# The first unit's beginning of the recurrence in the filler of differential attention

## Chip, cores and metric

One core of a Trainium2 chip. Times are device microseconds of one execution of the whole kernel, taken on the device. Engines: PE is TensorE, DVE VectorE, ACT ScalarE, POOL GpSimd, SP the sync engine, which issues nearly all DMAs here.

## The reference, cut to what matters

Two blocks of two layers each work on 512 latent tokens; the second block also carries 256 context tokens. In each layer of the second block (`l` = 0 and 1) a mixer computes four things from one projection: a gated linear recurrence with 4 heads of 128 in both directions, differential attention with 4 heads, a Fourier mix, and then the joint output projection.

```python
def gla_chunkwise(q, k, v, log_f, s0):
    # S_t = diag(f_t) S_{t-1} + k_t^T v_t ; o_t = q_t S_t   (per head)
...
def hgrn2_scan(q, v, z, lb, s0, reverse):
    f = lb + (1.0 - lb) * jax.nn.sigmoid(z.astype(jnp.float32))
    k = split_heads(1.0 - f, HG_HEADS)
    log_f = split_heads(jnp.log(f), HG_HEADS)
...
def diff_softmax_attend(q, keys, vals, lam):
    s = jnp.einsum('bqhmd,bkhmd->bhmqk', q, keys).astype(jnp.float32) * (DA_QK ** -0.5)
    p = jax.nn.softmax(s, axis=-1)
    w = p[:, :, 0] - lam * p[:, :, 1]
    return jnp.einsum('bhqk,bkhv->bqhv', w.astype(vals.dtype), vals)
```

In layer 0 both the latent and the context tokens are queries, in layer 1 only the latent ones.

## The kernel before

**One plan, five programs.** `order_of_work` yields lists of steps. All steps stand in one plan, and each engine's program runs through the plan and executes its own part of every step (`TENSOR`, `VECTOR`, `SCALAR`, `GPSIMD`, `SYNC` map a step to its function). So the order in which steps are yielded is the order of every engine's queue, and semaphores carry the rest. `Mark` notes where each engine stands, and `past(name)` is an event that waits until all four engines have passed it.

**Projections.** A weight slab is loaded by SP into one of two raw buffers, split by ACT (`w_hi`) and POOL (`w_lo`, L546), and used in three products a row (L708 to L710). `Prepare(n + 1)` goes out when slab `n` is taken. For f, q, b and g of one head a slab has 128 columns and gives two pieces, a half of the rows each; f and b always cover both sides (512 and 256 tokens: 24 products a piece), q and g both sides in layer 0 and the latent side in layer 1 (12 products). v has one slab for two heads and six pieces, one for each tile of 128 tokens. The gate steps (`GateExp`, `GateClip`, `GateLog`, `GateDone`) of a projection follow one piece apart. q and g hold their PSUM banks until `GateDone`.

**The mixer of the second block** is in `second_layer`. After the Fourier mix comes `Mark("turned")`, the inputs of differential attention (`inputs`, L3495 to L3497), and then the attention with the recurrence's first projections woven in. `weave(main, filler, steps)` yields a piece of attention, adds `steps` to what is owed, and yields one filler piece for each whole unit owed; what is left of the filler follows at the end. In layer 0 attention has 24 pairs and 26 steps, in layer 1 16 pairs and 18 steps. Pairs of latent queries are long (768 keys), those of context queries short (256 keys): in layer 0 steps 1 to 8 start long, 9 to 12 short, 13 to 20 long, 21 to 24 short pairs; the last two steps only finish. A step has the scores of its pair (L2541, TensorE), maxima (L2562, DVE), exponentials (ACT), the mix with the second map (ACT, L2605 DVE), the turn (L2614) of the pair before, and, every second step, the value products (L2628) of two pairs. After the last pair of each chunk and side comes a norm (`SubNorm`, L2660, L2669).

```python
    yield from weave(attention, rec.project(0), 14 / (24 if sides == 2 else 16))
    yield [Mark(tag + "attended")]
    attended = [past(tag + "attended")]
```

**The recurrence.** A unit is a head and a direction (`(0, 0)` first). `begin` makes its keys (`Keys`, POOL, L3029), clips f (`Floor`, DVE, L3038), takes logarithms (`Logs`, ACT), sums them along the tokens (`LogSums`, DVE scan, L3054), forms products within a token (`SamePairs`, TensorE, L3069), masks them (`SameMasked`, DVE, L3081), takes the keys' logarithm (`LogKeys`, ACT) and joins it (`KeySums`, DVE, L3099). Seven levels follow, each with `LevelDecays` (POOL L3117, DVE L3127, ACT), `LevelQueries` (DVE L3145), `LevelPairs` (TensorE L3165) and `LevelMasked` or `LevelFar`. `run` starts with `set_up` (which places buffers in memory that attention used, so all of them wait for `attended`, and has SP load the masks with L3009), then the beginning of unit (0, 0) with `MakeMasks` (two memsets of score buffers, L3019, and the cast of the masks to bytes, L3020) in it, and then the pipeline of levels; the next unit's beginning and the next head's projections f and q are its filler from the first step on.

Of the kernel before, what the change touches and what calls it, by code (L numbers as in the profile page):

```python
# [10 lines left out]
U8 = mybir.dt.uint8  # L11
# [300 lines left out]
def small(k, name, shape, dtype=F32):  # L312
# [10 lines left out]
    "gate_soft", "gate_clip", "gate_ready", "gla_masks", "gla_keys", "gla_floor", "gla_log",  # L323
# [2358 lines left out]
MakeMasks = namedtuple("MakeMasks", "m")  # L2682
# [33 lines left out]
class Recurrent:  # L2716
# [66 lines left out]

    def set_up(self, after):
        k, l, at = self.k, self.l, AT_WORK + 54
        self.gla = k.nc.alloc_sbuf_tensor_at(f"b{l}_gla", [P, 2, SMALL + 1, BLOCK], U8, offset=ARENA + (at + 21) * 1024)
        self.wide = place(k, f"b{l}_gla_wide", AT_WORK + 39, [2, SMALL + 1, BLOCK])
        self.near = [place(k, f"b{l}_near{i}", at + 21.5 + 0.75 * i, [ST + CT, BLOCK]) for i in range(2)]
        buffers = [place(k, f"b{l}_u{i}", at + 3 * i + (2 if i >= 7 else 0), [T2]) for i in range(10)]
        self.keys, self.scores = buffers[0:3], buffers[3:5]  # L2790
        self.keys_free, self.scores_free = [after] * 3, [after] * 2
        self.ex = [(b, after) for b in buffers[5:10]]
        self.near_free = [after] * 2
        self.start = after
        return [LoadMasks(self, after)]

    def begin(self, hc, d):
# [6 lines left out]
        u.f, u.keys, u.scores, u.near = u.buffers["fb"[d]], self.keys[n % 3], self.scores[d], self.near[n % 2]  # L2804
        u.n, u.keys_free, u.scores_free = n % 3, self.keys_free[n % 3], self.scores_free[d]
# [10 lines left out]
    def decays(self, item):  # L2816
        (hc, d), lv = item
        self.work[item], after = self.ex.pop(0)
        return [LevelDecays(self, self.units[hc, d], lv, self.work[item], after)]
# [75 lines left out]
    def run(self, beside, after):  # L2895
# [4 lines left out]
        first = [front + back for front, back in self.begin(0, 0)]  # L2900
        yield first[0] + first[1] + first[2] + [MakeMasks(self)] + first[3] + first[4]
        self.free[1] = {n: after + [(k.on["gla_masks"], self.l)] for n in self.free[1]}
        self.v_free[3] = after
# [108 lines left out]
def vector_make_masks(k, dve, st):  # L3012
    m = st.m
    dve.wait_ge(k.loads["gla_in"].sem, 16 * (m.l + 1))
    for sem, value in reached(k, m.start):
        dve.wait_ge(sem, value)
    on = k.on["gla_masks"]
    for scores in m.scores:
        k.nc.vector.memset(scores[:], 0.0).then_inc(on.sem, on.mark(dve, m.l))  # L3019
    k.nc.vector.tensor_copy(m.gla[:], m.wide[:]).then_inc(on.sem, on.mark(dve, m.l))  # L3020
# [847 lines left out]
```

## Time and profile before

| | |
|---|---|
| median of 3 runs | 3940.16 us (3934.35 to 3940.51) |
| the profiled execution | 3928.91 us, span 3927.6 us |
| granted TensorE clock, mean over the span | 0.949 |
| TensorE (PE) busy | 3580.3 us, 91% |
| DVE, ACT, POOL busy | 37%, 37%, 35% |
| attention of layer 0 | 1803 to 1982 us of the span |
| attention of layer 1 | 3091 to 3221 us of the span |

In the windows that are quoted below, a row is a stretch of the span in microseconds, its length, the busy time and number of instructions (or events) of each engine, the mean granted clock of TensorE as a share of 2.4 GHz, and the DMA engines' share and rate. In the timeline a row has start, length, engine, line, operation, output and inputs, and in brackets how long the engine stood idle before it and what ended that. In the groups by line the durations are minimum, median and maximum in nanoseconds.

### The profile page before, as it was taken

To read this page: it belongs to the slowest core of one execution; us is meant where nothing else is said; L and a number is where in the kernel's file an instruction comes from. 1 tells how busy PE (TensorE), PEld (TensorE's weight loads), DVE (VectorE), ACT (ScalarE), POOL (GpSimd) and SP (SyncE) were. 2 spreads that over 40 slices of the span, in tenths; PEclk is the share of its full clock that TensorE was granted. 3 is DMA by queue.
4 is the path that set the end of the run, shared out by engine and by line. 5 is a ranking of instruction groups with operands and counts; after the bars stand their busy time and mean duration, and the time that the engine had idled before them with its cause. 6 is when DMAs were issued, how large, how long until landed. Compare 5 with 4: busy or idle time off the path is not lost.

```text
span 3927.6 us, 58887 instructions
## 1 busy us (share of the span) xinstructions
PE 3580.3 (91%) x24258; PEld 2968.2 (76%) x24258; DVE 1463.1 (37%) x2838; ACT 1445.4 (37%) x2532; POOL 1374.4 (35%) x1196
## 2 busy tenths in 40 slices
PE   8989999999989999988789878999997878779999
PEld 7867888897767888866567677888885667677887
DVE  3424432234334422343455754111124346642113
ACT  4345333234344422333444443212123345543222
POOL 3312444444224444411044332322322215434443
PEclk9999999999989999988889889999998989889999
DMA  3133222222232232210022421212121101112231
GB/s 119 58 113 108 97 97 87 96 91 71 86 129 97 78 106 97 86 61 28 6 84 76 143 96 33 73 57 67 62 65 39 55 14 50 44 55 80 92 96 65
DMA packets 308621, 300.17 MB, mean 76 GB/s; under 512 B 6730, under 2 KB 306052, under 8 KB 308100
## 3 DMA queue, kind: packets, MB, share of 16 engines
q1 hardware_dynamic: 307876, 296.15, 23.5%
q8 instruction: 194, 3.18, 0.3%
q14 instruction: 71, 0.58, 0.1%
q10 hardware_dynamic: 480, 0.26, 0.0%
HBM read 292.19 MB, written 2.10 MB: 75 GB/s over the span
## 4 chain that ended last, share of the span: by engine, by line
PE 72%; DVE 8%; ACT 8%; POOL 5%; issue 3%; DMA 3%; SPq 1%; DVEq 0%; ACTq 0%; POOLq 0%
PE banks L708 21%; PE banks L710 20%; PE banks L709 20%; POOL w_lo L546 4%; ACT b_p L186 1%; ACT w_hi L186 1%; PE banks L2541 1%; ACT b_u L186 1%; ACT a_t L186 1%; DMA w_raw<-w_in 1%; ACT banks L186 1%; PE banks L1452 1%; PE banks L2355 1%; PE banks L1584 1%; DVE b_total L874 1%
## 5 line engine op out<-in xcount | busy, mean ns | idle before, releaser
L546 POOL TENSOR_TENSOR w_lo<-w_raw,w_hi 128x512 fp32r<-128x512 f32 (+1 forms) x912 | 1099.1, 1236 | 2085.3 <-ACT w_hi L186 2085.3
L708 PE MATMUL banks<-b_h,w_hi 128*128 128x512 f32 (+1 forms) x1728 | 623.5, 361 | 10.1 <-DVE b_h L2209 6.3
L709 PE MATMUL banks<-b_h,w_hi 128*128 128x512 f32 (+1 forms) x1728 | 610.1, 353 | 0.0
L710 PE MATMUL banks<-b_h,w_lo 128*128 128x512 f32 (+1 forms) x1728 | 606.7, 351 | 0.0
L186 ACT ACTIVATE w_hi<-w_raw 128x1024 fp32r<-128x1024 f32 (+1 forms) x472 | 420.7, 940 | 361.7 <-PE banks L710 279.4
L708 PE MATMUL banks<-a_h,w_hi 128*128 128x512 f32 (+1 forms) x1312 | 513.2, 391 | 5.8 <-POOL w_lo L546 5.8
L710 PE MATMUL banks<-a_h,w_lo 128*128 128x512 f32 (+1 forms) x1312 | 501.6, 382 | 0.0
L709 PE MATMUL banks<-a_h,w_hi 128*128 128x512 f32 (+1 forms) x1312 | 499.4, 381 | 0.0
L708 PEld LDWEIGHTS banks<-b_h,w_hi 128*128 128x128 f32 x1728 | 333.4, 193 | 64.5 <-ACT b_h L186 13.5
L710 PEld LDWEIGHTS banks<-b_h,w_lo 128*128 128x128 f32 x1728 | 333.8, 193 | 47.5
L709 PEld LDWEIGHTS banks<-b_h,w_hi 128*128 128x128 f32 x1728 | 333.7, 193 | 46.9 <-issue 1.6
L708 PEld LDWEIGHTS banks<-a_h,w_hi 128*128 128x128 f32 x1312 | 249.4, 190 | 71.1 <-issue 20.1
L710 PEld LDWEIGHTS banks<-a_h,w_lo 128*128 128x128 f32 x1312 | 249.3, 190 | 53.8
L709 PEld LDWEIGHTS banks<-a_h,w_hi 128*128 128x128 f32 x1312 | 249.9, 190 | 48.0
L186 ACT ACTIVATE b_u<-b_u 128x768 f32<-128x768 f32 (+1 forms) x140 | 101.5, 732 | 206.9 <-POOL b_u L3117 113.9
L708 PE MATMUL banks<-b_hidden,w_hi 128*128 128x512 f32 (+1 forms) x504 | 171.9, 341 | 1.8 <-DVE b_hidden L3439 1.8
L709 PE MATMUL banks<-b_hidden,w_hi 128*128 128x512 f32 (+1 forms) x504 | 171.3, 340 | 0.0
L710 PE MATMUL banks<-b_hidden,w_lo 128*128 128x512 f32 (+1 forms) x504 | 170.6, 339 | 0.0
L708 PE MATMUL banks<-a_hidden,w_hi 128*128 128x512 f32 (+1 forms) x352 | 129.9, 369 | 1.1 <-DVE a_hidden L1797 1.1
L1757 DVE TENSOR_TENSOR x<-x,banks 128x256 f32<-128x256 f32 (+1 forms) x96 | 48.8, 508 | 217.6 <-PE banks L710 217.6
L710 PE MATMUL banks<-a_hidden,w_lo 128*128 128x512 f32 (+1 forms) x352 | 127.9, 363 | 0.0
L709 PE MATMUL banks<-a_hidden,w_hi 128*128 128x512 f32 (+1 forms) x352 | 127.3, 362 | 0.0
(348 smaller groups left out, 6551.9 us busy)
## 6 DMA issues: line engine op xcount, KB each, us to landing
w_raw<-w_in SPq DMA_DIRECT2D x52, 1024.0 KB, 5.1
w_raw<-w_mod SPq DMA_DIRECT2D x48, 1024.0 KB, 5.2
w_raw<-w_up SPq DMA_DIRECT2D x44, 1024.0 KB, 5.1
w_raw<-w_ffn_in SPq DMA_DIRECT2D x40, 1024.0 KB, 5.1
w_raw<-w_down SPq DMA_DIRECT2D x16, 1024.0 KB, 5.2
w_raw<-w_in SPq DMA_DIRECT2D x32, 512.0 KB, 3.7
w_raw<-w_ffn_out SPq DMA_DIRECT2D x16, 768.0 KB, 4.7
w_raw<-w_ffn_out SPq DMA_DIRECT2D x16, 640.0 KB, 4.4
```

The source lines that it names most:

```text
L186: return self.engine.activation(out, in_, func, **kw)
L546: pool.engine.tensor_tensor(slab.home[1][:, flat], k.raw[slab.n % 2][:, flat], slab.home[0][:, flat].bitcast(F32), ALU.subtract).then_inc( ...
L708: nc.tensor.matmul(out, w_hi, x_hi, start=first, stop=False)
L709: nc.tensor.matmul(out, w_hi, x_lo, start=False, stop=False)
L710: return nc.tensor.matmul(out, w_lo, x_hi, start=False, stop=last)
L874: k.nc.vector.tensor_tensor(total, total, nm.room.squares, ALU.add).then_inc(on.sem, on.mark(dve, (nm.name, n)))
L1452: done = k.nc.tensor.matmul(k.bank[use.bank][:, j * n:(j + 1) * n], m.qk[rows, 2 * st.g + j, st.i * P:(st.i + 1) * P], m.qk[rows, 6 + 2 * ...
L1584: done = k.nc.tensor.matmul(k.bank[use.bank][HD * j:HD * j + HD, i * P:(i + 1) * P], col, k.ident[:], start=True, stop=True)
L1757: k.nc.vector.tensor_tensor(st.dst, st.dst, st.src, ALU.add).then_inc(k.drained[use.bank].sem, k.drained[use.bank].mark(dve, use.empty))
L2355: done = k.nc.tensor.matmul(k.bank[use.bank][:, 0:width], m.half[:, st.i0 + i, st.c, s, :], st.mat[:, s, i, :], start=i + s == 0, stop=i = ...
L2541: k.nc.tensor.matmul(k.bank[use.bank][:, 0:b - a], m.dq[at:at + 32, st.c, st.i * P:(st.i + 1) * P], m.dk[at:at + 32, st.c, a:b], start=Tru ...
```

## The change

The load and the cast of the masks stand ahead of attention, and the beginning of unit (0, 0) is a part of attention's filler, between the projections f, q and b, v, g of head 0. The first key buffer, the first block buffer (`near`) and the masks have places that attention doesn't use; they wait for `turned` only. The other buffers of `set_up` keep waiting for `attended`; clearing the two score buffers is a step of its own there (`ZeroScores`), with its own semaphore. `Unit` gets its score buffer when its first level starts. The rate is 19/24 (19/16) in place of 14/24 (14/16).

```diff
-MakeMasks = namedtuple("MakeMasks", "m")
+MakeMasks = namedtuple("MakeMasks", "m after")
+ZeroScores = namedtuple("ZeroScores", "m after")
@@ class Recurrent
+    def masks(self, after):
+
+        k, l, at = self.k, self.l, AT_WORK + 54
+        self.gla = k.nc.alloc_sbuf_tensor_at(f"b{l}_gla", [P, 2, SMALL + 1, BLOCK], U8, offset=ARENA + (at + 35) * 1024)
+        self.wide = place(k, f"b{l}_gla_wide", at + 35.5, [2, SMALL + 1, BLOCK])
+        self.near = [place(k, f"b{l}_near{i}", at + 22 - i, [ST + CT, BLOCK]) for i in range(2)]
+        self.keys = [place(k, f"b{l}_keys{i}", at + kb, [T2]) for i, kb in enumerate((29, 0, 3))]
+        self.keys_free, self.near_free = [after, None, None], [after, None]
+        return [LoadMasks(self, after), MakeMasks(self, after)]
+
     def set_up(self, after):
         k, l, at = self.k, self.l, AT_WORK + 54
-        self.gla = k.nc.alloc_sbuf_tensor_at(f"b{l}_gla", [P, 2, SMALL + 1, BLOCK], U8, offset=ARENA + (at + 21) * 1024)
-        self.wide = place(k, f"b{l}_gla_wide", AT_WORK + 39, [2, SMALL + 1, BLOCK])
-        self.near = [place(k, f"b{l}_near{i}", at + 21.5 + 0.75 * i, [ST + CT, BLOCK]) for i in range(2)]
-        buffers = [place(k, f"b{l}_u{i}", at + 3 * i + (2 if i >= 7 else 0), [T2]) for i in range(10)]
-        self.keys, self.scores = buffers[0:3], buffers[3:5]
-        self.keys_free, self.scores_free = [after] * 3, [after] * 2
-        self.ex = [(b, after) for b in buffers[5:10]]
-        self.near_free = [after] * 2
-        self.start = after
-        return [LoadMasks(self, after)]
+        buffers = [place(k, f"b{l}_u{i}", at + kb, [T2]) for i, kb in enumerate((9, 12, 6, 15, 18, 23, 26))]
+        self.scores, self.ex = buffers[0:2], [(b, after) for b in buffers[2:7]]
+        self.keys_free[1:] = [after] * 2
+        self.near_free = [after if events is None else events for events in self.near_free]
+        self.scores_free = [[(k.on["gla_zero"], l)]] * 2
+        self.free[1] = {n: after for n in self.free[1]}
+        self.v_free[3] = self.start = after
+        return [ZeroScores(self, after)]
@@ begin
-        u.f, u.keys, u.scores, u.near = u.buffers["fb"[d]], self.keys[n % 3], self.scores[d], self.near[n % 2]
-        u.n, u.keys_free, u.scores_free = n % 3, self.keys_free[n % 3], self.scores_free[d]
+        u.f, u.keys, u.scores, u.near = u.buffers["fb"[d]], self.keys[n % 3], None, self.near[n % 2]
+        u.n, u.keys_free, u.scores_free = n % 3, self.keys_free[n % 3], None
@@ decays
+        if lv == 0:
+            u = self.units[hc, d]
+            u.scores, u.scores_free = self.scores[d], self.scores_free[d]
@@ run
         yield self.set_up(after)
-        first = [front + back for front, back in self.begin(0, 0)]
-        yield first[0] + first[1] + first[2] + [MakeMasks(self)] + first[3] + first[4]
-        self.free[1] = {n: after + [(k.on["gla_masks"], self.l)] for n in self.free[1]}
-        self.v_free[3] = after
@@ vector_make_masks
+def vector_zero_scores(k, dve, st):
+    m, on = st.m, k.on["gla_zero"]
+    for sem, value in reached(k, st.after):
+        dve.wait_ge(sem, value)
     for scores in m.scores:
         k.nc.vector.memset(scores[:], 0.0).then_inc(on.sem, on.mark(dve, m.l))
-    k.nc.vector.tensor_copy(m.gla[:], m.wide[:]).then_inc(on.sem, on.mark(dve, m.l))
@@ vector_level_far
-    dve.wait_ge(k.on["gla_masks"].sem, k.on["gla_masks"].at(m.l))
@@ scalar_near_spread
-    act.wait_ge(k.on["gla_masks"].sem, k.on["gla_masks"].at(m.l))
@@ second_layer
     yield from inputs
-    yield from weave(attention, rec.project(0), 14 / (24 if sides == 2 else 16))
+    beginning = ([step for part in parts for step in part] for parts in rec.begin(0, 0))
+    yield rec.masks(turned)
+    first = chain_of([rec.project(0, "fq"), beginning, rec.project(0, "bvg")])
+    yield from weave(attention, first, 19 / (24 if sides == 2 else 16))
     yield [Mark(tag + "attended")]
```

## Rows read from the trace of the kernel before

**Rows 1.** The page, part 1: busy time of an engine.
```profile
PE 3580.3 (91%) x24258; PEld 2968.2 (76%) x24258; DVE 1463.1 (37%) x2838; ACT 1445.4 (37%) x2532; POOL 1374.4 (35%) x1196
```

**Rows 2.** Timeline of TensorE at the two handovers: the first unit's SamePairs.
```profile
1988.34 0.87 PE L3069 MATMUL banks<-b_r_q,b_u 128*32 128x32 f32 x48 [6.30 <-POOL b_u L3029]
...
3226.85 0.65 PE L3069 MATMUL banks<-b_r_q,b_u 128*32 128x32 f32 x32 [5.67 <-POOL b_u L3029]
```

**Rows 3.** Windows of layer 0, from the first attention scores to the first LevelPairs.
```profile
1803.05:1859.22 56.17, 44.82 (x275) 33.38 (x275) 28.24 (x48) 28.37 (x55) 5.89 (x8) 0.85 0.09 29
1859.22:1887.50 28.28, 22.06 (x136) 17.22 (x135) 11.70 (x31) 16.15 (x38) 5.36 (x5) 0.88 0.07 19
1887.50:1946.16 58.66, 43.42 (x287) 32.16 (x287) 29.64 (x53) 28.43 (x59) 2.81 (x4) 0.80 0.00 1
1946.16:1982.04 35.88, 25.76 (x146) 20.19 (x146) 10.25 (x32) 12.02 (x33) 2.79 (x4) 0.81 0.00 0
1982.04:1988.34 6.30, 0.00 (x0) 0.00 (x1) 2.06 (x4) 3.39 (x6) 0.89 (x2) 0.76 0.03 6
1988.34:1999.17 10.83, 10.83 (x97) 9.27 (x97) 7.66 (x11) 3.56 (x5) 3.01 (x3) 0.82 0.55 163
```

**Rows 4.** Windows of layer 1: steps 1 and 2, 3 to 16, the rest, the handover.
```profile
3091.42:3104.82 13.40, 8.08 (x46) 6.50 (x46) 6.70 (x11) 6.97 (x13) 1.85 (x3) 0.87 0.00 0
3104.82:3215.83 111.01, 93.74 (x631) 71.38 (x631) 56.63 (x100) 59.25 (x116) 15.44 (x18) 0.91 0.06 20
3215.83:3221.18 5.35, 3.48 (x33) 2.19 (x31) 0.85 (x2) 1.12 (x2) 0.00 (x0) 1.00 0.00 0
3221.18:3226.85 5.67, 0.00 (x0) 0.00 (x0) 1.78 (x3) 3.06 (x5) 0.88 (x2) 0.78 0.03 4
3226.85:3237.79 10.94, 10.94 (x80) 9.34 (x81) 7.20 (x11) 3.35 (x5) 3.40 (x4) 0.80 0.40 114
```

**Rows 5.** Groups by line of what moves or stays at the handover.
```profile
L3029 POOL TENSOR_SCALAR b_u<-b_r_f x8: 831/838/1132, 1987.5 to 3382.5; 128x768 f32<-128x768 f32 x8
L3038 DVE TENSOR_SCALAR b_r_f<-b_r_f x8: 548/829/1529, 1988.4 to 3387.5; 128x768 f32<-128x768 f32 x8
L3054 DVE TENSOR_TENSOR_SCAN b_r_f<-resets,b_r_f x8: 1736/1758/1826, 1990.4 to 3392.7; 128x768 f32<-128x768 bf16 x8
L3081 DVE TENSOR_TENSOR b_near<-banks,b_gla x16: 275/316/358, 1994.0 to 3422.2; 128x192 f32<-128x192 f32 x8, 128x128 f32<-128x128 f32 x8
L3099 DVE TENSOR_TENSOR b_u<-b_u,b_r_f x8: 949/958/1041, 1994.3 to 3406.6; 128x768 f32<-128x768 f32 x8
L3019 DVE MEMSET b_u<- x4: 698/698/698, 1992.3 to 3231.6; 128x768 f32 x4
L3117 POOL TENSOR_TENSOR b_u<-b_r_f,b_u x56: 619/881/2306, 1995.3 to 3422.0; 128x384 f32<-128x384 f32 x28, 128x256 f32<-128x256 f32 x28
```

**Rows 6.** Waits of SP's own queue, 1985 to 2060: total, times, longest.
```profile
SPq L168 <- ACT b_r_g L186: 114.9, 1, 114.9
```

**Rows 7.** Windows of a bare step, a filled one, a cold stretch; then single pieces.
```profile
1905.10:1909.86 4.76, 2.37 (x16) 1.35 (x15) 2.33 (x4) 2.02 (x5) 0.00 (x0) 1.00 0.00 0
3171.53:3176.67 5.14, 5.14 (x39) 4.20 (x38) 2.61 (x5) 2.40 (x6) 0.00 (x0) 1.00 0.00 0
3156.45:3171.53 15.08, 12.95 (x65) 9.25 (x65) 5.69 (x9) 7.92 (x14) 0.00 (x0) 0.56 0.01 1
...
1931.51:1934.54 3.03, 3.03 (x28) 2.90 (x26) 1.81 (x4) 1.71 (x4) 0.00 (x0) 1.00 0.02 5
1950.55:1955.39 4.84, 4.84 (x27) 4.71 (x25) 1.42 (x6) 0.89 (x2) 0.00 (x0) 0.58 0.02 3
1966.36:1973.16 6.80, 6.80 (x26) 5.67 (x24) 1.21 (x5) 1.82 (x4) 2.79 (x4) 0.61 0.00 0
1974.58:1978.90 4.32, 4.32 (x26) 3.77 (x26) 1.38 (x5) 1.54 (x6) 0.00 (x0) 1.00 0.00 0
```

**Rows 8.** Waits within 1803 to 1999: total, times, longest, in us.
```profile
PE banks L2541 <- ACT b_p L186: 11.4, 5, 2.4
```

More of the change, by code:

```diff
@@ L322 @@
     "rope_sin", "rope_cos", "rope_sum", "diff_max", "diff_over", "diff_minus", "diff_probs", "diff_mixed", "sub_square", "sub_normed",
-    "gate_soft", "gate_clip", "gate_ready", "gla_masks", "gla_keys", "gla_floor", "gla_log",
+    "gate_soft", "gate_clip", "gate_ready", "gla_masks", "gla_zero", "gla_keys", "gla_floor", "gla_log",
     "gla_sums", "gla_log_key", "gla_key_sums", "gla_gap_key", "gla_gap_query", "gla_decay", "gla_query", "gla_tile",
@@ L3012, in vector_make_masks @@
 def vector_make_masks(k, dve, st):
-    m = st.m
+    m, on = st.m, k.on["gla_masks"]
     dve.wait_ge(k.loads["gla_in"].sem, 16 * (m.l + 1))
-    for sem, value in reached(k, m.start):
+    for sem, value in reached(k, st.after):
         dve.wait_ge(sem, value)
-    on = k.on["gla_masks"]
+    k.nc.vector.tensor_copy(m.gla[:], m.wide[:]).then_inc(on.sem, on.mark(dve, m.l))
+def vector_zero_scores(k, dve, st):
+    m, on = st.m, k.on["gla_zero"]
+    for sem, value in reached(k, st.after):
+        dve.wait_ge(sem, value)
     for scores in m.scores:
         k.nc.vector.memset(scores[:], 0.0).then_inc(on.sem, on.mark(dve, m.l))
-    k.nc.vector.tensor_copy(m.gla[:], m.wide[:]).then_inc(on.sem, on.mark(dve, m.l))
 def gpsimd_keys(k, pool, st):
@@ L3719 @@
     MakeMasks: vector_make_masks,
+    ZeroScores: vector_zero_scores,
     Floor: vector_floor,
```

## Prediction

> **What bounds the kernel now.** I read the page first: TensorE is busy 91% of the span [rows 1]. So only stretches where TensorE stands still or waits on a chain can give time. The timeline of TensorE shows two such places, one in each of the two passes of the second block (l = 0 and l = 1): the handover from differential attention to the recurrence. There the 48 (32) small products of SamePairs, L3069, start only after 6.30 us and 5.67 us of idling that POOL's Keys (L3029) end [rows 2]. The windows of both passes then show what stands around the handover. For l = 0 attention takes 179.0 us (the first four windows of [rows 3]) with TensorE busy 136.1, so it idles 43 us more in small gaps; the idle handover is the fifth window; the sixth, 10.83 us, holds SamePairs and the two halves of the next head's f projection, after which the first LevelPairs starts. For l = 1 attention takes 129.8 us, then 5.67 idle and 10.94 of the same work [rows 4]. The granted clock is 0.80 to 0.88 in attention, that is, parts of it at 1.2 GHz.
>
> **What the plan does, piece by piece.** A filler piece follows an attention step when the owed rate reaches 1. Before, the filler had 14 pieces with projection work (f1 f2 q1 q2 b1 b2 v0 to v5 g1 g2) and then the gate of g; the rate 14/24 put g2 after step 24 of 26 (14/16: after step 16 of 18). Afterwards f and q come first, the steps of the beginning follow, and b, v, g come last, at 19/24 and 19/16. Counting the sums out for l = 0: f1, f2, q1, q2 after steps 2, 3, 4, 6 (before: 2, 4, 6, 7); gates and Keys after 7 to 9, Floor 11, Logs with LogSums and SamePairs 12, LogKeys with SameMasked 13, KeySums 14; b1 b2 v0 v1 after 16 to 19, v2 v3 v4 after 21 to 23, v5 after 25, g1 after 26, and g2 with the gate of g behind everything. For l = 1: f1 f2 q1 q2 after 1 to 4, no projection after 5 to 10, b1 and b2 both after 11, v0 to v3 after 12 to 15, v4 and v5 after 16, g1 after 17, g2 after 18.
>
> **The moved instructions.** POOL Keys 0.84, DVE Floor (0.55 to 1.53, median 0.83), the scan 1.76, SameMasked 0.32, KeySums 0.96 [rows 5]: DVE 3.6 us a pass with Floor at 0.55. TensorE's SamePairs, 0.87 and 0.65 [rows 2], and ACT's two Ln move too; the Ln fall where ACT waits for DVE's maxima, and cost nothing, or one of them a step (under 2 us in all) if that wait is gone. Keys cost POOL nothing: between two slabs it idles there. At the handover Floor ran beside the second unit's Keys on POOL; in the filler POOL has nothing beside it. The Trainium skill (SBUF, State Buffer; Who interferes with whom) says that a tensor_scalar can lock the port pair that VectorE shares with GpSimd, so that one blocks the other; by it Floor costs 0.55, by the median 0.83, a difference of 0.6 us in all. In bare steps DVE works half the time (2.33 of 4.76 us, [rows 7]) but in a chain with ACT, so I charge the 3.6 us in full; the bounds are 0 and 3.6. The two memsets (0.70 each, [rows 5]) stay at the handover as ZeroScores. POOL's second Keys and first LevelDecays (0.84 and 0.88 or more [rows 5]) run beside them; they are longer than the memsets and DVE's own LevelDecays, or shorter by under 0.3: nothing. The masks' load leaves the place where it held SP's queue for 114.9 us [rows 6] and stands ahead of the attention; the next weight slab and the modulation slab behind it can be issued sooner. The cover is long before and after: nothing. SP can issue it while the dv tokens are projected, long before DVE reaches MakeMasks, so DVE won't wait with the first maxima behind it; if it did, that would cost a landing, some 3 us once a pass, which the upper end holds. The cast itself falls while TensorE forms the first scores. The moved tile buffers, and the waits that fall away with them, cost nothing by themselves.
>
> **Sum for l = 0.** Steps 1 to 8: the same four pieces; 0. Steps 9 to 12 (short keys, 28.28 us, TensorE 22.06, [rows 3]) lose b1, b2 and v0. A two-sided half costs 4.32 at full and 6.80 at mostly half clock, a v piece 3.03 or 4.84 [rows 7]; I take 5.6 twice and 3.0. That leaves 7.9 of TensorE and 6.2 of idling; SamePairs 0.9, Floor and the scan 2.3, and 2 of waits that the pieces covered make 19.3: -9. Steps 13 to 20 (58.66) get two b for two v (+2.6) and SameMasked and KeySums (+1.3), but their pieces stand behind one another, where a long step took 5.14 at full clock instead of a bare 4.76 [rows 7], so that the alternation of cold and warm ends: -4; together 0. Steps 21 to 26 (35.88) have v2 to v5 for v5, g1, g2: 4.84 + 3 x 3.03 = 13.9 for 16.0: -2. The handover was 6.30 + 10.83 = 17.1; now g1, g2, f1, f2 of the next head run without a gap: 6.80 + 3 x 4.32 = 19.8: +2.6. Behind g2 stand the gate of g, then Keys, LevelDecays, an exponential and LevelQueries, before LevelPairs can start. The gate takes 6.30 less Keys' 0.84 and a hop, 5.2 [rows 2, 5], and 0.8 less without the norm's logarithm ahead of it on ACT; with Keys 0.84, LevelDecays 0.9 to 1.4 and some 1.8 for the last two I get 8.4, and the two halves cover 8.6: just hidden. l = 0: **-8.4 us**.
>
> **Sum for l = 1.** The first two steps (13.40, TensorE 8.08) have 5.3 us of waiting that f1 alone can't fill, since it stands behind it; f1 after step 1 fills it and f2 takes its old place: 13.0, -0.4. Steps 3 to 16 (111.0) lose f2, g1, g2, some 11.3 of TensorE, of which over half was hidden (a filled long step 5.14, a bare one 4.76); with the 3.6 of DVE, six bare steps and two double pieces I get 108.7: -2.3. The last two steps (5.35) get g1, partly under waits: +2.4. The handover was 16.6; now g2, which has two thirds of the columns (2.9 to 4.5; I take 3.9), and two halves of 4.4: 12.7, -3.9. l = 1: **-4.2 us**.
>
> Together -12.6. The profiled execution took 3928.91 (span 3927.6) and lies 11.25 below the median 3940.16; a difference of this size carries over, so the forecast stands against the median: 3940.16 - 12.6, **3928 us**. What a measurement of this kernel can tell from no change is about 0.2%, 7.9 us. Bounds of the unknown: the idling that bare steps show without a piece, 0 to 3 us a stretch; the clock in them (below); the share of the hidden work, which moves each pass by 3 us.
>
> **Rivals.** (1) *The cover was worth as much as the gap.* The gap is 12.0 us in both passes [rows 2]; if the g pieces that leave were three quarters hidden, and the DVE operations cost all their 7.2, then steps 9 to 12 give 6 instead of 9 and l = 1 gives 1 instead of 4.2: -6.4 and a little more for uneven pieces, 3935. For it: filled odd steps cost 0.4 us more than bare ones. Against: the short steps, whose PE share is 78%, hide little. Chance 0.27.
> (2) *The bare steps go cold*, which ends slower. Thirteen long steps have no projection after the change (with the short ones, nine steps in a row for l = 0 and six for l = 1), where TensorE has little to do. The row at clock 0.56 [rows 7] is such a stretch: one even step with a norm and a v piece, and 15.08 us. A bare odd step holds 2.37 us of TensorE at full clock [rows 7], an even one with its value products about 4 (my estimate), 3.2 in the mean. At half clock that doubles; with half of the growth under the chain of DVE and ACT a step costs 1.7 us more: 13 x 1.7 = 22, so +9.5 after the gain, 3950. It decides from 12.6 / 1.7, more than seven of the thirteen, on. For it: clock 0.80 to 0.85 even with pieces between. Against: bare steps 4.76 stood at 1.00. Chance 0.11. The Trainium skill (TensorE: Matmul & The Clock Gate; HAM oscillation — how this bites in real kernels) says that gaps between bursts of products drop the array to half clock. The rows after the gap agree, at 0.82 and 0.80 [rows 3, 4]; by it the closed handover also gives back some 3.0 us of slow products, a sum of -15.6, and the opened stretches lead to this rival.
> (3) *More is freed.* q holds two PSUM banks from step 4 to 9 instead of 6 to 14, so score products wait less (five waits of about 2.3 us end with ACT's exponentials now [rows 8]), and the handover's following work runs warm: if three of the five are gone, and the products after the gap run at full clock (10.83 and 10.94 less SamePairs, 1.5, and four halves of 4.32, so 3.0): -12.6 - 6.9 - 3.0, 3918. Chance 0.12.
> (4) *It doesn't do what it says*: the idle stretch stays, because LevelPairs wait for the gate of g, Keys and LevelDecays. Worked out above: 8.6 against 8.6. A hop too many costs 1 us a pass, no more. It is in the range, not a case of its own.
>
> **Numbers.** The forecast case 0.50, rivals 0.27, 0.11, 0.12. Faster by over 0.2% (below 3932.3): 0.9 of the first, all of (3), a fifth of (1): 0.62. Slower by over 0.2% needs (2) nearly whole: 0.09. Within: 0.29. The range runs from (3) with 4 us to spare to (2) in its half: 3914 to 3943.
>
> **What would show it.** Right: no idling of 5 to 6 us before L3069 at the handover, SamePairs within attention, the last attention product followed at once by 96 (60) products of w_in; the distance from the first attention score to the first LevelPairs 196.1 us now, 188 after, and 146.4 now, 142 after; steps 9 to 12 about 19 us. Wrong: steps 5 to 15 at a granted clock under 0.75 and bare long steps of 6.5 us and more (rival 2), steps 9 to 12 over 22 (rival 1), or idling before L3165 after the handover (rival 4).

## The result and the profile after

The changed kernel takes **3913.75 us** (median of 4 runs, 3911.91 to 3918.01) where the kernel before took 3939.04 in the same call: ratio 0.9939 [0.9922, 0.9957]. Five more runs in a later call gave 3917.53 against 3934.88: 0.9953 [0.9939, 0.9966]. So the medians differ by 17 to 25 us where 12.6 had been worked out; the first median lies 0.25 us below the forecast range, the second inside it. The profiled execution is the one of 3911.91 us, span 3910.6, that is 17.0 us less span than before.

Part 1 of the page of the changed kernel, to be held against [rows 1]: TensorE's busy time has not moved, so what went is idling.

```profile
PE 3581.8 (92%) x24258; PEld 2964.5 (76%) x24258; DVE 1456.0 (37%) x2839; ACT 1446.0 (37%) x2531; POOL 1376.6 (35%) x1196
```

The timeline of TensorE of the changed kernel at the two handovers answers to [rows 2]. The idling that Keys ended is gone; what stands there now is the first LevelPairs (L3178), after 0.75 us of idling in layer 0 and none in layer 1.

```profile
1990.35 0.62 PE L3178 MATMUL banks<-b_u 128*32 128x32 f32 x48 [0.75 <-DVE b_u L3158]
...
3222.16 0.46 PE L3178 MATMUL banks<-b_u 128*32 128x32 f32 x32
```

The windows of the changed kernel, cut at the same steps as [rows 3] (five rows, since the idle stretch is no longer one of its own):

```profile
1804.23:1861.63 57.40, 44.82 (x275) 33.65 (x275) 29.52 (x51) 29.16 (x57) 6.97 (x9) 0.85 0.09 28
1861.63:1880.42 18.79, 13.04 (x112) 8.03 (x111) 9.98 (x27) 11.15 (x29) 0.00 (x0) 0.63 0.00 1
1880.42:1935.65 55.23, 48.09 (x294) 33.54 (x287) 31.74 (x54) 33.29 (x64) 7.79 (x8) 0.75 0.07 20
1935.65:1972.65 37.00, 25.16 (x171) 21.36 (x172) 11.21 (x35) 11.77 (x33) 0.00 (x0) 0.86 0.00 1
1972.65:1990.35 17.70, 16.95 (x97) 14.55 (x97) 4.98 (x11) 6.14 (x11) 5.90 (x7) 1.00 0.18 61
```

and those that answer to [rows 4] (steps 1 and 2, 3 to 16, the last two, the handover):

```profile
3081.50:3093.95 12.45, 12.45 (x71) 9.52 (x71) 6.55 (x12) 6.98 (x13) 3.10 (x4) 1.00 0.13 41
3093.95:3203.53 109.58, 88.67 (x615) 66.22 (x615) 59.72 (x105) 59.36 (x114) 11.58 (x13) 0.84 0.07 20
3203.53:3210.95 7.42, 6.21 (x47) 4.66 (x46) 0.85 (x2) 2.50 (x6) 2.80 (x4) 1.00 0.18 51
3210.95:3222.16 11.21, 11.21 (x61) 9.42 (x60) 5.32 (x9) 4.87 (x8) 3.68 (x4) 1.00 0.05 14
```

From the first attention score to the first LevelPairs: layer 0 went from 196.1 to 186.1 us, layer 1 from 146.4 to 140.7. The rest of the span (before, between and behind the two intervals) lost 1.3 us. Read the clock column against the length: steps 9 to 12 stand at 0.63, lower than any row of [rows 3, 4], and are the stretch that got shorter by most.

In the table, "attention" runs from the first score to the last product of the last norm, "handover" from there to the first LevelPairs, both read from one profiled execution of each kernel. The last two columns are the median of the timed runs and the ratio to the kernel before as timed in the same call; e0 to e3, then e4, e5, e6 and e8, then e9 to e11 were timed in three different calls. One execution each of e4, of e11 and of the kernel before took 11.8 to 15.3 ms, in a slow state, and is left out.

| kernel | attention 0 | handover 0 | attention 1 | handover 1 | median us | ratio |
|---|---|---|---|---|---|---|
| before | 178.99 | 17.13 | 129.76 | 16.61 | 3934 to 3939 | 1 |
| changed | 168.42 | 17.70 | 129.46 | 11.20 | 3913.75 | 0.9939 [0.9922, 0.9957] |
| e0 changed, again | 170.91 | 17.71 | 129.47 | 11.20 | 3917.53 | 0.9953 [0.9939, 0.9966] |
| e1 layout alone | 178.47 | 14.10 | 125.66 | 12.62 | 3924.88 | 0.9972 [0.9961, 0.9983] |
| e8 e1, Keys wait | 178.94 | 17.14 | 125.60 | 16.89 | 3929.28 | 0.9990 [0.9977, 1.0003] |
| e5 move in layer 0 only | 168.34 | 17.70 | 129.92 | 12.63 | 3918.22 | 0.9963 [0.9949, 0.9978] |
| e4 steps ride on pieces | 175.73 | 17.69 | 136.34 | 11.22 | 3929.38 | 0.9994 [0.9980, 1.0008] |
| e6 VectorE work doubled | 171.47 | 17.69 | 132.48 | 11.20 | 3922.20 | 0.9976 [0.9966, 0.9987] |
| e2 rate 14 | 161.06 | 31.88 | 116.28 | 28.24 | 3925.85 | 0.9976 [0.9965, 0.9987] |
| e3 rate 23 | 173.57 | 10.34 | 135.91 | 9.01 | 3912.35 | 0.9938 [0.9925, 0.9952] |
| e9 23 and 19 | 173.22 | 10.35 | 128.92 | 11.20 | 3908.91 | 0.9931 [0.9916, 0.9946] |
| e10 e9, zeros late | 173.57 | 10.35 | 129.31 | 11.20 | 3908.78 | 0.9933 [0.9920, 0.9945] |
| e11 warmed | 171.26 | 17.69 | 131.20 | 11.20 | 3930.54 | 0.9989 [0.9977, 1.0001] |

### The profile page after: what moved, and what is told of

Same layout as the page of the kernel before. It is cut to its first block and busy times, and to the rows that moved or that the text cites. A ratio compares the mean times of both kernels' runs of the same rounds, so it can differ in the third digit from the quotient of the medians.

```text
span 3910.6 us, 58877 instructions
## 1 busy us (share of the span) xinstructions
PE 3581.8 (92%) x24258; PEld 2964.5 (76%) x24258; DVE 1456.0 (37%) x2839; ACT 1446.0 (37%) x2531; POOL 1376.6 (35%) x1196
## 5 line engine op out<-in xcount | busy, mean ns | idle before, releaser
L708 PEld LDWEIGHTS banks<-a_h,w_hi 128*128 128x128 f32 x1312 | 249.5, 190 | 74.0 <-issue 19.8
```

The source lines that it names most:

```text
L708: nc.tensor.matmul(out, w_hi, x_hi, start=first, stop=False)
```

## The experiments

**e0: the changed kernel again**, to have the noise of interval and median.

> The changed kernel once more, for the size of its gain. The two profiles differ by 17.0 us (of which 15.7 lie between the first attention scores and the first LevelPairs of both passes), the medians by 25. If 17 is the gain, the ratio comes out at 0.9957; if the runs without a profile hold another 8 us, at 0.9936.

The intervals came out at 188.6 and 140.7; steps of the same instructions differ by 2.5 us in layer 0 and by 0.01 in layer 1 between two executions. A difference under 3 us in layer 0 says nothing by itself. Nearly all of the 2.5 us lie in steps 21 to 26, which took 39.32 us at a mean clock of 0.78 where the window of the changed kernel above has 37.00 at 0.86. TensorE's busy time in them differs by just as much, 27.49 against 25.16 us. The rest of the span is no quieter: e0's whole span is only 7.4 us shorter than before (3920.2 against 3927.6), although its two intervals are 13.2 us shorter.

```profile
1940.72:1980.04 39.32, 27.49 (x171) 23.69 (x172) 11.19 (x35) 11.82 (x33) 0.00 (x0) 0.78 0.00 1
```

**e1: the tile buffers alone.** The beginning goes back to the handover; the separate places of keys, masks and block buffer, the early masks and the separate zeroing stay.

```diff
-    beginning = ([step for part in parts for step in part] for parts in rec.begin(0, 0))
-    first = chain_of([rec.project(0, "fq"), beginning, rec.project(0, "bvg")])
-    yield from weave(attention, first, 19 / (24 if sides == 2 else 16))
+    first = rec.project(0)
+    yield from weave(attention, first, 14 / (24 if sides == 2 else 16))
@@ run
-        yield self.set_up(after)
+        zero = self.set_up(after)
+        first = [front + back for front, back in self.begin(0, 0)]
+        yield first[0] + first[1] + first[2] + zero + first[3] + first[4]
```

> Only the buffers, the early load and cast of the masks and the separate clearing of the scores; the beginning of the first unit stays at the handover and the rate stays 14/24. Theory (the gain is the closed handover): 0 to 2 us faster than before, the idle stretches of 6.3 and 5.7 us before the first SamePairs stay. Rival (the masks' load in SP's queue or the buffers brought part of it): 8 us or more faster.

Nothing to 2 us of gain was expected here and 10 were measured (3924.88 against 3934.88), about half of the whole gain, without the move. The timeline of TensorE in this kernel shows SamePairs (L3084) directly behind the norm's products, where before TensorE stood idle for 6.30 us between the two; the wait is now ahead of LevelPairs (L3180), 4.87 us for the decays and queries. POOL's timeline shows why: Keys of the first unit run at 1976.83, eleven microseconds before attention ends at 1987.75.

```profile
1987.05 0.70 PE L2660 MATMUL banks<-b_dt,pair_c 128*128 128x256 f32 x2 [0.88 <-ACT b_dt L186]
1987.68 0.63 PE L3084 MATMUL banks<-b_r_q,b_keys 128*32 128x32 f32 x48
...
2001.85 0.87 PE L3180 MATMUL banks<-b_u 128*32 128x32 f32 x48 [4.87 <-DVE b_u L3160]
```

```profile
1976.83 0.84 POOL L3044 TENSOR_SCALAR b_keys<-b_r_f 128x768 f32<-128x768 f32 x1
```

**e8: e1 with one wait given back.** All three key buffers wait for the end of attention, as before; everything else of e1 stays.

```diff
-        self.keys_free[1:] = [after] * 2
+        self.keys_free = [after] * 3
```

> The kernel with the buffers, early masks and the beginning at the handover, but the first key buffer waits for the end of attention again. There the first SamePairs followed the norm at once and the handovers took 14.1 and 12.6 us, where before they took 17.1 and 16.6. Theory (POOL's Keys, free to run when the gate of f is done, is what that kernel gains): SamePairs wait 5.5 to 6.5 us again and the handovers take 16.5 to 17 and 16 us. Rival (the earlier masks and SP's queue bring it): the handovers stay at 14.1 and 12.6.

The handovers return to 17.14 and 16.89, and the timeline to the picture of [rows 2]. So of the whole layout it is **the freed key buffer** that shortens the handover, by 3.0 and 4.3 us (e1 against e8); against the kernel before in its own call each median is lower by 10.0 and 5.0 us. What e8 has left of the layout (early masks, separate zeros, other places) has a ratio of 0.9990 [0.9977, 1.0003]: no difference that could be told.

The windows of the four handovers (e8's two, then e1's two) split the 3.0 and 4.3 us. About half is idling of TensorE that went (6.28 to 4.87 and 5.68 to 3.56 us); the other half is TensorE's own work, 10.86 to 9.23 and 11.21 to 9.06 us for the same products, at a mean clock of 0.97 and 1.00 where 0.80 stood.

```profile
1983.14:2000.28 17.14, 10.86 (x96) 9.31 (x96) 9.44 (x14) 6.94 (x11) 4.33 (x5) 0.80 0.01 2
3218.35:3235.24 16.89, 11.21 (x80) 9.58 (x80) 8.61 (x13) 6.41 (x10) 4.96 (x6) 0.80 0.00 0
1987.75:2001.85 14.10, 9.23 (x97) 7.90 (x97) 7.93 (x13) 6.64 (x11) 2.38 (x3) 0.97 0.01 2
3222.69:3235.31 12.62, 9.06 (x80) 7.73 (x81) 7.31 (x12) 5.98 (x10) 1.88 (x2) 1.00 0.00 0
```

The timeline of TensorE in e8:

```profile
1982.44 0.70 PE L2660 MATMUL banks<-b_dt,pair_c 128*128 128x256 f32 x2 [0.88 <-ACT b_dt L186]
1989.42 0.87 PE L3084 MATMUL banks<-b_r_q,b_keys 128*32 128x32 f32 x48 [6.28 <-POOL b_keys L3044]
...
3224.03 0.66 PE L3084 MATMUL banks<-b_r_q,b_keys 128*32 128x32 f32 x32 [5.68 <-POOL b_keys L3044]
```

**e5: the move in layer 0 only**, layer 1 as in e1.

```diff
-    first = chain_of([rec.project(0, "fq"), beginning, rec.project(0, "bvg")])
-    yield from weave(attention, first, 19 / (24 if sides == 2 else 16))
+    first = chain_of([rec.project(0, "fq"), beginning, rec.project(0, "bvg")]) if l == 0 else rec.project(0)
+    yield from weave(attention, first, 19 / 24 if l == 0 else 14 / 16)
```

`run` begins unit (0, 0) of layer 1 as e1 does.

> The beginning is moved into the filler for l = 0 alone; for l = 1 only the buffers and the early masks are changed, at 14/16. The distances from first attention score to first LevelPairs in the profiles were 186.1 and 140.7 us in the changed kernel, 192.6 and 138.3 with the buffers alone. Theory (the move pays where half of the steps are short and costs where all are long): 186 to 189 and 138 to 139, so 2 us faster than the changed kernel. Rival (138.3 was a lucky state of the clock, before it was 146.4 with the same order in attention): 142 for l = 1, 1 to 2 us slower than the changed kernel.

Layer 0 agrees with the changed kernel to 0.1 us. In layer 1 the rival came true, not the theory: the interval took 142.55, which is 1.9 more than with the move, but e1, with the same order of instructions there, took 138.28, 2.4 less. The difference is all in attention: 129.92 against 125.66, and the kernel before and e8, again in that order, took 129.76 and 125.60. In e1 the granted clock of this stretch was 0.95, in the kernel before 0.91 ([rows 4] with the row below). So **what the move gives in layer 1 lies between a gain of 1.9 and a loss of 2.4 us** and goes with which of two courses the clock takes. By the ratios (e5 0.9963, e0 0.9953, with overlapping intervals) no difference can be told. The same holds for the comparison with the kernel before: layer 1's interval is 5.7 us shorter than in its profile, but only 1.8 us shorter than in e8's (142.49), which does there what the kernel before does and took the faster course.

The window of e1 over attention of layer 1:

```profile
3097.03:3222.69 125.66, 101.22 (x715) 77.02 (x719) 64.21 (x114) 67.33 (x131) 18.10 (x21) 0.95 0.09 26
```

The two courses differ in two places only. The step that stands in [rows 7] with 15.08 us at clock 0.56 took 12.56 at 0.74 in e1 (first row below), and the end of attention, from the last pair's scores, took 15.77 at 0.89 in the kernel before (second row) and 14.21 at 1.00 in e1 (third row); e5 has 15.14 and 15.78, e8 has 12.57 and 14.21. Together that is 4.1 us, and TensorE's busy time in the two places differs by 4.1 us too. There products at half clock do lengthen attention by what they take more.

```profile
3162.04:3174.60 12.56, 10.43 (x64) 7.48 (x64) 5.29 (x9) 6.78 (x12) 0.00 (x0) 0.74 0.07 21
3205.41:3221.18 15.77, 11.56 (x83) 8.42 (x82) 5.80 (x11) 6.27 (x12) 3.06 (x4) 0.89 0.00 0
3208.48:3222.69 14.21, 10.00 (x90) 7.15 (x93) 5.80 (x11) 6.28 (x12) 3.87 (x5) 1.00 0.13 38
```

**e4: no bare steps.** The beginning's steps are added to projection pieces from the eighth on, at 12.4/24 and 12.5/16, so that projections are spread evenly again.

```diff
-    first = chain_of([rec.project(0, "fq"), beginning, rec.project(0, "bvg")])
-    yield from weave(attention, first, 19 / (24 if sides == 2 else 16))
+    first = beside_pieces(rec.project(0), beginning, 8)
+    yield from weave(attention, first, 12.4 / 24 if sides == 2 else 12.5 / 16)
@@
+def beside_pieces(pieces, others, first):
+    n = 0
+    for piece in pieces:
+        if not isinstance(piece, Tail):
+            n += 1
+            if n >= first:
+                piece = piece + next(others, [])
+        yield piece
+    for one in others:
+        yield one
```

> The steps of the beginning ride on the filler pieces from the eighth on (with v1 to v5) instead of standing between q and b, and the rate is 12.4/24 and 12.5/16, so that g1 follows the last step as in the changed kernel and no long run of steps is without projection. Theory that bare steps at half clock cost (granted clock 0.63 in steps 9 to 12 and 0.75 in 13 to 20 of the changed kernel): 4 us or more faster than the changed kernel, clock over 0.8 in attention. Rival (the bare steps pay, because short steps hide nothing): for l = 0 steps 9 to 12 take 27 us again and the pass is 3 to 6 us longer, for l = 1 up to 3 us shorter.

The handovers are those of the changed kernel to 0.02 us, and the attentions are 5 to 7 and 7 us longer: the whole gain is gone (0.9994). So the theory that the bare steps' low clock costs more than 4 us is out; the rival had layer 0 right, but expected layer 1 to be up to 3 us shorter. The windows of this kernel, steps 9 to 12 and 13 to 20:

```profile
1866.14:1888.90 22.76, 17.93 (x111) 13.31 (x110) 9.21 (x27) 12.93 (x32) 4.98 (x4) 0.93 0.08 23
1888.90:1950.24 61.34, 46.37 (x336) 34.69 (x335) 33.28 (x61) 31.13 (x61) 3.90 (x5) 0.78 0.03 9
```

Steps 9 to 12 at clock 0.93 take 22.76 us, at 0.63 in the changed kernel 18.79. These two rows don't hold the same work, since two pieces fall into them in e4 and none in the changed kernel. The whole attention does: in layer 1 both kernels have the same products there, TensorE is busy for 106.4 us in e4 and 107.3 in the changed kernel, and e4 takes 6.9 us longer, so all of it is idling. Here gathering the projections behind a bare stretch pays and evenness doesn't. Two things moved at once, though, the pieces and the beginning's own steps, and no run separates them.

**e11: bare steps kept warm** by five products (128x128 by 128x512) ahead of eight of the filler's steps between q and b, in both layers; their result is not used.

```diff
     first = chain_of([rec.project(0, "fq"), beginning, rec.project(0, "bvg")])
+    first = warmed(rec, first, range(4, 12))
@@
+def warmed(rec, pieces, where):
+    for n, piece in enumerate(pieces):
+        if n in where:
+            use = rec.k.banks.take(0)
+            rec.k.banks.give(use)
+            piece = type(piece)([Warm(rec, use)] + piece)
+        yield piece
@@
+def tensor_warm(k, pe, st):
+    h = st.m.hx.hi
+    wait_drained(k, pe, st.use)
+    for i in range(5):
+        done = k.nc.tensor.matmul(k.bank[st.use.bank][:, 0:S], h[:, 0, 0:P], h[:, 1, 0:S], start=True, stop=True)
+    done.then_inc(k.full[st.use.bank].sem, k.full[st.use.bank].mark(pe, st.use.full))
```

> The changed kernel with five extra products (128x128 by 128x512, float32r, result not used) ahead of eight of the filler's steps, those between the q and the b pieces of both passes: TensorE has something to do in the bare steps. If the low clock there (0.63 in steps 9 to 12, 0.75 in steps 13 to 20) costs time, the clock rises in these windows and the interval gets shorter, by up to 1.7 us a step as rival (2) of the prediction priced it, 5 us or more a pass. If the steps are bound by the chain of VectorE and ScalarE, the products, some 1.1 us at full clock and 2.2 at half, go into idle time: interval within 1.5 us of the changed kernel's 186 to 189 and 140.7, whatever the clock. If TensorE is the bound in spite of its idle time, each pass gets up to 9 us longer.

The windows of this kernel, the first three rows of layer 0, and the group of its added products (shortest, median, longest in ns):

```profile
1801.81:1861.74 59.93, 48.22 (x294) 35.96 (x295) 29.52 (x51) 30.16 (x59) 6.96 (x9) 0.89 0.09 27
1861.74:1882.11 20.37, 15.86 (x132) 10.21 (x131) 11.52 (x30) 11.26 (x30) 0.00 (x0) 0.83 0.00 1
1882.11:1936.48 54.37, 46.99 (x294) 33.32 (x287) 30.22 (x52) 32.02 (x62) 7.79 (x8) 0.78 0.07 20
```

```profile
L3078 PE MATMUL banks<-b_h x40: 387/396/775, 1842.8 to 1880.9; 128*128 128x512 f32 x40
```

The clock of steps 9 to 12 rises from 0.63 to 0.83, and they take 20.37 us, not less than 18.79. (VectorE's scan falls into step 12 here and into step 13 in the changed kernel; steps 9 to 13 together take 24.24 and 24.04 us.) Over layer 0 the interval is 188.95 (186.1 and 188.6 without the products), layer 1 142.4 (140.7). This alone doesn't tell a clock that costs nothing from one whose cost the added products eat up. VectorE's queue does: the windows below run from its mix (L2605) of the ninth pair to that of the eleventh, first in the changed kernel, then here. Eight of the added products start between them.

```profile
1866.79:1877.74 10.95, 7.09 (x40) 4.34 (x38) 5.26 (x15) 5.28 (x14) 0.00 (x0) 0.66 0.00 1
1865.43:1876.51 11.08, 7.31 (x49) 4.28 (x47) 5.25 (x16) 5.28 (x14) 0.00 (x0) 0.93 0.01 2
```

At 0.66 the stretch took 10.95 us and at 0.93 11.08, with TensorE idle for almost 4 us in both. So in these bare short steps the low clock costs nothing that warmth gives back, and the chain of VectorE and ScalarE sets their length. For the long bare steps no run shows it so cleanly. The median, 13 us above e0's (3930.54 against 3917.53, in different calls), is more than the two intervals show (0.3 to 2.8 and 1.7 us); the profiled execution, 3917.59, was the fastest (the others reach up to 3938), and what is longer in the others was not profiled.

**e6: VectorE's moved work doubled.** Six more passes over 128x768 in the beginning of unit (0, 0): one at Floor, three ahead of the scan, two at KeySums; 3.3 us a layer by Floor's 0.55.

```diff
+def again(k, dve, u, ap, sem, n):
+    on = k.on[sem]
+    for i in range(n):
+        k.nc.vector.tensor_scalar(ap, ap, 1.0, None, ALU.mult).then_inc(on.sem, on.mark(dve, (u.id, "again", i)))
+        dve.wait_ge(on.sem, on.at((u.id, "again", i)))
```

> The changed kernel with six more passes over 128x768 on DVE in each pass of the block (0.55 us each by the median of Floor there, 3.3 us; they multiply by 1.0 in place) within Floor, LogSums and KeySums of the moved unit, so DVE's share of it is nearly doubled. The prediction charged the moved DVE work in full: 3.3 us a pass longer. Rival (DVE has room in bare steps): under 1 us a pass.

Layer 1 is 3.0 us longer, layer 0 between 0.5 and 3.0 (189.2 against 188.6 and 186.1), the median 4.7 above e0's (in another call). The steps in which the added passes stand say it more sharply: layer 0's steps 9 to 15 took 42.27 us, against 38.83 and 38.81 in the two profiles of the changed kernel, and layer 1's steps 5 to 10 took 43.55 against 40.51. So VectorE's work in bare steps costs about its own length, 3.4 and 3.0 us for 3.3, and the charge of the prediction was right; what hides it in layer 0's sum is the spread of steps 21 to 26.

**e2 and e3: the rate**, 14 and 23 instead of 19 in both layers.

```diff
-    yield from weave(attention, first, 19 / (24 if sides == 2 else 16))
+    yield from weave(attention, first, 14 / (24 if sides == 2 else 16))
```

> The changed kernel with the old rate 14/24 and 14/16: in both passes v2 to v5, g1 and g2 are left for the end of attention. Theory: a v piece in the filler is hidden by a third to a half, so leaving four more outside costs 1 to 1.5 us each, 4 to 6 us a pass: 8 to 12 us slower than the changed kernel, 5 to 9 us faster than before. Rival (a piece in the filler costs its whole time): no difference from the changed kernel.

> The changed kernel at 23/24 and 23/16: all pieces and the gate of g lie within attention, nothing but the norm ends it. Theory: the handover is then the chain Keys, LevelDecays, exponential, LevelQueries, 4.6 us, under the two halves of the next f (8.6 us): no idling, so the handover falls from 17.7 and 11.2 us to about 9 each, and attention grows by what g1 and g2 aren't hidden, 3 to 8 us a pass: within 4 us of the changed kernel. Rival (the chain after attention stays open without g behind it): 4 to 8 us slower.

At 14 the projections are left over and run behind attention: handovers of 31.9 and 28.2 us, more than attention gets shorter. The median is 8.3 us above e0's, as expected. At 23 the handovers fall to 10.34 and 9.01, and layer 0's interval gains 2.2 to 4.7 us, while layer 1's loses 4.3. Perhaps the pieces have nothing more to fill there; no row here tests that. The median is 5.2 us below e0's.

**e9: 23 in layer 0, 19 in layer 1**, which e3 and the changed kernel point to. **e10** adds the memsets of the score buffers two levels later.

```diff
-    yield from weave(attention, first, 19 / (24 if sides == 2 else 16))
+    yield from weave(attention, first, (23 / 24) if sides == 2 else (19 / 16))
```

```diff
@@ set_up (e10)
-        return [ZeroScores(self, after)]
+        self.zero = [ZeroScores(self, after)]
+        return []
@@ end of a unit's level (e10)
+            if self.zero and lv == 2:
+                yield self.zero
+                self.zero = None
```

> Only the filler's rate for l = 0 is raised, from 19/24 to 23/24; l = 1 keeps 19/16. My theory: the faster rate helps where attention has 26 long steps of which the last carried g1 and left g2 for the handover (interval from the first attention score to the first LevelPairs 183.9 us in the kernel with 23 in both, 186.1 to 188.6 in the changed kernel), and hurts for l = 1 (144.9 against 140.7). Together 183.9 and 140.7, 2 to 5 us less than the changed kernel in the profile, a median of 3909 to 3914. Rival: what the intervals gain at a rate is lost or regained by the granted clock of later steps, so that intervals of two kernels don't combine: then the sum of the two intervals stays at 327 to 329, and the median at 3914 to 3917.

> As the kernel before it in this call, and the two memsets of the score buffers are emitted two levels later, so that they no longer run beside POOL's first LevelDecays. Theory: LevelDecays on POOL falls from 2.20 to about 1.4 us, and the 0.75 us that TensorE idles ahead of the first LevelPairs goes where it is there; with the faster rate the handover is shorter and depends more on that chain, so 0.5 to 1.5 us less in each pass. Rival: POOL's LevelDecays is as long without the memsets, since DVE's own LevelDecays runs beside it: nothing changes, the intervals agree within 0.5 us.

The intervals combine as expected: 183.6 and 140.1. The median, 3908.91, is 5 us below the lower one of the changed kernel, and with e10's 3908.78 the lowest here. The intervals of the ratios overlap (0.9931 [0.9916, 0.9946] against 0.9939 and 0.9953), so this further gain isn't clear of noise. The window of e9's handover in layer 0 has no idling left at all:

```profile
1983.60:1993.95 10.35, 10.35 (x49) 8.76 (x47) 5.27 (x9) 2.78 (x5) 6.13 (x6) 0.80 0.00 1
```

In e10 POOL's LevelDecays (128x384) fell, from 2.21 to 1.17 us. The first row is POOL's timeline in e9, with the two memsets beside it (the second row, VectorE); the third is that of e10, without them:

```profile
1987.04 2.21 POOL L3130 TENSOR_TENSOR b_u<-b_r_f,b_keys 128x384 f32<-128x384 f32 x1
...
1986.29 1.51 DVE L3033 MEMSET b_u<- 128x768 f32 x2 [0.28 <-issue]
```

```profile
1981.09 1.17 POOL L3134 TENSOR_TENSOR b_u<-b_r_f,b_keys 128x384 f32<-128x384 f32 x1
```

A microsecond less on POOL changes no time: the handovers are 10.35 and 11.20 in both, since the products of TensorE cover the chain. So LevelDecays got shorter as the theory had it, and the handover didn't. That the memsets alone caused it is not shown: with them gone VectorE's own LevelDecays came earlier too, so that in e10 nothing on VectorE ran beside POOL's.

## Why the direction was right and the size too small

**The term that was mis-sized** is the handover. The sum took "6.80 + 3 x 4.32 = 19.8" for the four halves of layer 0, one of them at mostly half clock, and 12.7 for layer 1; the profile has 17.70 and 11.20, all at clock 1.00. These 3.5 us are more than the whole difference between the sum and the profile (12.6 against 15.7).

**The step that failed in the mechanism** is the sentence that "the moved tile buffers, and the waits that fall away with them, cost nothing by themselves". They cost nothing, but they bring something: a wait that falls away frees an engine to run ahead. Before, POOL's Keys waited for the end of attention because their buffer lay in attention's space, not because their input was late. In e1 that wait is gone and the handovers are 3.0 and 4.3 us shorter than in e8, where nothing but this wait is back. So the gain is not the price of moving the beginning alone, as the sum had it, but of the move and the freed buffer together. It is no term on top of the sum, because the moved Keys need a free buffer anyway. By the medians of one call the layout with the freed buffer gives 10 us (e1 against before), and the move 7 on top (e0 against e1). In the profiles the move brings 4.0 to 6.5 us in layer 0 (e1's 192.6 against 188.6 and 186.1) and nothing that can be told in layer 1.

**The sum's terms**, forecast against measured (profiled execution of the changed kernel):

| term | forecast | measured |
|---|---|---|
| l = 0, steps 1 to 8 | 0 | +1.2 |
| steps 9 to 12 | -9 | -9.5 |
| steps 13 to 20 | 0 | -3.4 |
| steps 21 to 26 | -2 | +1.1 |
| handover | +2.6 | +0.6 |
| l = 1, steps 1 and 2 | -0.4 | -0.95 |
| steps 3 to 16 | -2.3 | -1.4 |
| last two | +2.4 | +2.1 |
| handover | -3.9 | -5.4 |
| sum | -12.6 | -15.7 |

Steps 9 to 12 came out right in length by luck, by two errors that cancel: TensorE was busy for 13.04 us, not 7.9 and 0.9, because it ran at clock 0.63; the rest shrank from 10.5 to 5.75. It is also the plainest row against rival (2): products at half clock fit into time that VectorE and ScalarE set anyway. The other terms of layer 0 are off by up to 3.4 us each, about what two executions of the same kernel differ by. The handovers are 2.0 and 1.5 us shorter than forecast because all their products ran at full clock, 1.00 in both rows where 0.82 and 0.80 stood [rows 3, 4]. The Trainium skill (TensorE: Matmul & The Clock Gate; HAM oscillation — how this bites in real kernels) says that gaps between bursts drop the array's clock; at the handover the trace agrees, since the rows without a gap are at 1.00; in e9, though, a handover without a gap stood at 0.80, so the gap is not the only thing that sets the clock there. And in the bare steps, where the same rule leads to rival (2) and its 22 us, the clock did drop and no loss followed. The sum that the prediction gave with the closed handover warm was -15.6, and the profile has -15.7; with e0's -13.2 beside it, part of this agreement is luck.

With e0, whose two intervals together are 13.2 us shorter than before, the sum of the intervals was forecast nearly right. But 5.7 us of either sum are layer 1's, which shrink to 1.8 if the kernel before had taken the faster course there, as e8 did. The medians differ by 17 to 25, more than either sum, and no profile shows where the rest lies. The profiled execution of before lay 11 us below its median, so the step "a difference of this size carries over" put the forecast against a median of three runs that later calls gave as 3934 to 3935; against that, 3913.75 to 3917.53 is a gain of 17 to 21.

The wait of the score products in the changed kernel (1804 to 1991; total, times, longest) answers to [rows 8]:

```profile
PE banks L2541 <- ACT b_p L186: 7.8, 4, 2.4
```

**The points one by one.** VectorE's 3.6 us charged in full: e6 bears it out, with 3.4 and 3.0 us for 3.3. Floor took 0.55 us in the filler, and 1.09 us for the second unit at the handover beside POOL, so the shorter of the prediction's two lengths was the right one. The masks' load and the longer SP queue cost nothing that e8 shows. Rival (1) is out: steps 9 to 12 took 18.8, not over 22. Rival (2) is out as a loss of 22 us, though its clock was right: the granted clock fell to 0.63 and 0.75 in steps 9 to 20, e11 raised it and won nothing, and e4 removed the bare steps and lost the gain (0.9994). The sign named for it did appear, since the six bare long steps of layer 1 (5 to 10) took 6.8 us in the mean at clock 0.66. It was a poor sign: the moved VectorE work stands in the same steps and lengthens them too, as e6 shows. Rival (3) comes nearest in the number, 3918 for the measured 3913.75 and 3917.53, with a chance of 0.12, and is half true in its mechanism: the warm handover is there, while score products waited for ScalarE's exponentials 7.8 us, four times, where 11.4 and five stood [rows 8]; two were forecast. Rival (4), that LevelPairs would wait: 0.75 us in layer 0, none in layer 1; the 8.6 us of cover against a chain of 8.4 (8.6 where the rival states it) was about right.

**Open.** Why the granted clock takes two courses in attention of layer 1 with the same order of instructions there (125.6 us in e1 and e8, 129.8 in the kernel before and e5); what of the medians' 17 to 25 us lies outside the two intervals; and where e11's slower executions lose their time.

## What to carry to other kernels

When a change moves a buffer, list which instruction's wait goes with the old place and ask how early that instruction could then run; this can be worth as much as moving the instruction in the plan. Extra work of VectorE in a step that its chain with ScalarE bounds costs about its own length, so count it in full. In this kernel the products were better gathered than spread. If the clock column falls, look at what bounds the stretch before pricing the clock: in the bare short steps a low clock cost nothing (10.95 us at 0.66 against 11.08 at 0.93), while in one filled step and at the end of layer 1's attention the lower clock added as much as TensorE's busy time grew (4.1 us). And compare stretches of the same instructions, in two executions of the same kernel, before a difference of a few microseconds is given a cause.

## What had not been expected of the hardware

- Within one kernel the time of an execution goes with the mean granted clock: over 154 timed executions of the kernel before and of the experiments, 0.001 of clock goes with 2.5 us (correlation -0.85 about each group's own mean), for instance 3901 us at 0.952 and 3915 at 0.949 in e9. Most of the spread of 10 to 20 us between runs goes with it; which of the two causes the other is not shown.
- POOL's tensor_tensor over 128x384 took 2.21 us in e9, with VectorE's second memset (0.70 us) and VectorE's own LevelDecays (0.50 us) beside it, and 1.17 us in e10, with nothing of VectorE beside it. Its 1.04 us more are longer than that LevelDecays; which of the two instructions slows it is not shown.
- The same stretch of instructions had two lengths that went with the granted clock: 15.08 us at 0.56 and 12.56 at 0.74, while another, bare of projections, took 10.95 at 0.66 and 11.08 at 0.93.
